# Projection tiles of one head pair alternated with scores and V products of the pair ahead

## The edit

The tiles of one pair (36, without z) and the score packs and V products of the pair ahead of it are issued in alternation, in 9 rounds of 36 slots: round 0 has tiles only, round 8 scores only. For this q, k and V get a second buffer, the exponentials 16 buffers instead of 4, the packs of a head are reordered (8 of group 0, then four times two of group 1 and one of group 2), and the V products of a head run in four passes, one for each quarter of the queries, into one of two banks, with all packs of that quarter behind one another. Scores have two banks, tiles three, the norm sums one. z of all pairs is made ahead of round 0 and its SiLU is kept in uT; GpSimd multiplies it into the reciprocal. The mask product of a pack is one instruction where its blocks have one width. x is written to DRAM at the end of layer 0 and read back during the last round, and w_out is loaded and gated in that round.

The diff, cut to its core (of the old loop the order of scores and V products is shown, the first lines; the other lines taken out can be read in the kernel above):

```diff
-            for h in range(2):
-                started = set()
-                for i in range(0, NPK, 2):
-                    pe_scores(e, hp, h, i)
-                    pe_scores(e, hp, h, i + 1)
-                    if i >= 2:
-                        pe_pv(e, hp, h, i - 2, started)
-                        pe_pv(e, hp, h, i - 1, started)
-                pe_pv(e, hp, h, NPK - 2, started)
-                pe_pv(e, hp, h, NPK - 1, started)
...
+PACKS = [(0, p) for p in packs_of(0)]
+for _r in range(4):
+    PACKS += [(1, p) for p in packs_of(1)[2 * _r:2 * _r + 2]] + [(2, packs_of(2)[_r])]
 NPK = len(PACKS)
+NP0 = 8
...
+UNITS = []
 for _g in range(3):
+    UNITS += [("v", _g, 0, 0), ("qk", _g, 0, 0), ("qk", _g, 0, 1), ("v", _g, 0, 1), ("qk", _g, 0, 2), ("qk", _g, 0, 3),
+              ("v", _g, 0, 2), ("qk", _g, 1, 0), ("v", _g, 0, 3), ("qk", _g, 1, 1), ("qk", _g, 1, 2), ("qk", _g, 1, 3)]
+NU = len(UNITS)
+QK_ORDER = [u for u in UNITS if u[0] == "qk"]
+V_ORDER = [u for u in UNITS if u[0] == "v"]
+VT_AT = {12 * _g + p: [4 * _g + b for b in bs] for _g in range(3) for p, bs in ((9, (0,)), (10, (1, 2)), (11, (3,)))}
+PV_LAG = 2
+NSLOT0, NSLOT1 = 10, 6
...
+def packs_at(it, u):
+    if it == 0:
+        return range(0)
+    n = 2 * NPK
+    return range(n * (it - 1) + u * n // NU, n * (it - 1) + (u + 1) * n // NU)
+def passes_behind(p):
+    p -= PV_LAG
+    if p < 0 or p % NPK < NP0 or (p % NPK - NP0) % 3 != 2:
+        return []
+    return [4 * (p // NPK) + (p % NPK - NP0) // 3]
...
+    zall = arena.alloc([8, 768], BF16)
...
+    PT = [arena.alloc([512], BF16) for _ in range(12)]
...
+    gsl = [arena.alloc([8, 384], BF16) for _ in range(3)]
+    Em = [arena.alloc([6, 256], BF16) for _ in range(2)]
+    qk_off = arena.off
+    qk = [[[arena.alloc([S], BF16) for _ in range(2)] for _ in range(3)]]
...
+    x1_d = nc.dram_tensor("x1_spill", [NT, 128, D], F32, kind="Internal").ap()
...
+        pe_z1(e, 0)
         pe_norm_t(e, 1, 3, xn1)
+        for t4 in range(1, 4):
+            pe_z1(e, t4)
+    def pe_z1(e, t4):
+        if t4 == 0:
+            e.wait_ge(d_zall[0], 16)
+            e.wait_ge(d_zall[1], 16)
+            e.wait_ge(s_t2, 32)
+        e.wait_ge(s_hTa, 16 + 8 * (t4 + 1))
+        for hp in range(8):
+            n = 8 * t4 + hp
+            if n >= 4:
+                e.wait_ge(s_z1, n - 3)
+            for dc in range(8):
+                w = zall[:, dc, hp * 128:(hp + 1) * 128] if hp < 6 else zall2[:, dc, (hp - 6) * 128:(hp - 5) * 128]
+                r = e.matmul(banks[2 + n % 4][:, :], lhsT=w, rhs=hT[:, dc, t4 * 512:(t4 + 1) * 512], start=(dc == 0),
+                             stop=(dc == 7))
+            r.then_inc(s_zp, 1)
...
+        for tt in range(NT):
+            e.wait_ge(s_x1, 2 * (tt + 1))
+            e.dma_start(out=x1_d[tt], in_=xs[:, tt, :]).then_inc(d_xst, 16)
...
+    def slot_of(p):
+        head, i = p // NPK, p % NPK
+        if i < NP0:
+            n = NP0 * head + i
+            return n % NSLOT0, 4 * ((n - NSLOT0) // NP0) + 3
+        n = (NPK - NP0) * head + i - NP0
+        return NSLOT0 + n % NSLOT1, (n - NSLOT1) // 3
+    def pe_unit(e, s):
+        hp, (kind, g, j, t) = unit_at(s)
+        bank = s % 3
+        if s == 0:
+            e.wait_ge(s_hTa, 48)
+        if s == 2:
+            e.wait_ge(s_z1, 32)
+        if s >= 3:
+            if qk_at(s - 3) is not None:
+                e.wait_ge(s_qk, qk_at(s - 3) + 1)
             else:
+                e.wait_ge(s_vcp, v_at(s - 3) + 1)
+        if s % 12 == 0:
+            e.wait_ge(d_w1[g], 16 * (hp + 1))
+        c0 = 256 if kind == "v" else 128 * j
+        for dc in range(8):
+            if dc == 4:
+                pe_norm(e, s - 1)
+            o, h = banks[bank][:, :], hT[:, dc, t * 512:(t + 1) * 512]
+            if g < 2:
+                o, h = blocked(o, g), h.rearrange("p (a k i) -> p a k i", a=4, i=(8, 32)[g])
+            r = e.matmul(o, lhsT=gsl[g][:, dc, c0:c0 + 128], rhs=h, start=(dc == 0), stop=(dc == 7))
+        r.then_inc(s_proj, 1)
+    def pe_norm(e, s):
+        n = qk_at(s)
+        if n is None:
             return
+        e.wait_ge(s_sq, n + 1)
+        if n >= 1:
+            e.wait_ge(s_ln, n)
+        e.matmul(banks[3][:, :], lhsT=bdones, rhs=sq2[n % 2][:, :], start=True, stop=True).then_inc(s_nrm, 1)
+    def pe_ring(e, r):
...
+        if r < 2:
+            e.wait_ge(s_z1, 32)
+        elif RING_ALL[r - 2][0] == "sc":
+            e.wait_ge(s_exp, RING_ALL[r - 2][1] + 1)
         else:
...
+    def pe_pv(e, a):
+        head, r4 = a // 4, a % 4
+        hp, h = head // 2, head % 2
+        acc = banks[6 + a % 2]
+        if a >= 2:
+            e.wait_ge(s_uT, a - 1)
+        else:
+            e.wait_ge(s_x1, 32)
+        if a % 8 == 0:
+            e.wait_ge(s_vst, 12 * (hp + 1))
+            e.wait_ge(s_von, 6)
+        e.wait_ge(s_msk, NPK * head + NP0 + 3 * r4 + 3)
+        first = True
+        for i in list(range(NP0)) + [NP0 + 3 * r4 + k for k in range(3)]:
+            g, pack = PACKS[i]
+            for kb, ncol, off in pack:
+                pt = PT[slot_of(NPK * head + i)[0]][:, off:off + ncol]
+                nb = ncol // 128
+                if g == 0:
+                    o = acc[:, :].rearrange("p (a k i) -> p k a i", a=4, i=8)[:, kb:kb + nb, :, :]
+                    m = pt.rearrange("p (k r a i) -> p r k a i", k=nb, r=4, a=4)[:, r4, :, :, :]
+                elif g == 1:
+                    o = acc[:, :].rearrange("p (a k i) -> p k a i", a=4, i=32)[:, kb % 4:kb % 4 + nb, :, :]
+                    m = pt.rearrange("p (k a i) -> p k a i", a=4, i=32)
                 else:
+                    o, m = acc[:, kb % 4 * 128:(kb % 4 + 1) * 128], pt
+                r = e.matmul(o, lhsT=Vt[hp % 2][g][:, kb, 64 * h:64 * h + 128], rhs=m, start=first, stop=False,
+                             skip_group_check=True)
+                first = False
+        r.then_inc(s_pv, 1)
...
+    def pe_layer1(e):
+        for s in range(NSLOTS):
+            if unit_at(s):
+                pe_unit(e, s)
+            else:
+                pe_norm(e, s - 1)
+            for p in packs_in(s):
+                pe_scores(e, p)
+                for a in passes_behind(p):
+                    pe_pv(e, a)
+            for v in vts_in(s):
+                pe_vt(e, v)
+        for a in passes_in(NSLOTS):
+            pe_pv(e, a)
...
+    def act_den(e, a):
+        nlo, dlo = (0, 64) if a // 4 % 2 == 0 else (64, 0)
+        r = rd[a % 2][nlo:nlo + 64, :]
+        e.wait_ge(s_pv, a + 1)
+        if a >= 2:
+            e.wait_ge(s_uT, a - 1)
+        e.activation(out=r, in_=banks[6 + a % 2][dlo:dlo + 64, :], func=AF.Ln).then_inc(s_lnd, 1)
+        e.wait_ge(s_lnd, a + 1)
+        e.activation(out=r, in_=r, func=AF.Exp, scale=-1.0).then_inc(s_rd, 1)
...
+        for s in range(NSLOTS + 2):
+            for p in packs_in(s - 1):
+                act_exp(e, p)
+            for a in passes_in(s - 1):
+                act_den(e, a)
+            act_rstd(e, s - 1)
+            act_square(e, s)
...
+        for s in range(NSLOTS + 4):
+            dve_v(e, s - 1)
+            for v in vts_in(s - 1):
+                dve_vst(e, v)
+            for p in packs_in(s - 1):
+                dve_mask(e, p)
+            dve_qk(e, s - 1)
+            for a in passes_in(s - 3):
+                dve_num(e, a)
+            if s in WOG_AT:
+                wog1_mul(e, 2 * WOG_AT.index(s), s_wog1)
...
+    def pool_rz(e, a):
+        hp, nlo, cs = a // 8, 64 * (a // 4 % 2), slice(a % 4 * 512, (a % 4 + 1) * 512)
+        r = rd[a % 2][nlo:nlo + 64, :]
+        if a > 0:
+            e.wait_ge(s_rz, a)
+        e.wait_ge(s_rd, a + 1)
+        e.tensor_tensor(out=r, in0=r, in1=uT[nlo:nlo + 64, hp, cs], op=ALU.mult).then_inc(s_rz, 1)
...
+        if len(set(widths)) == 1:
+            n, w = len(widths), widths[0]
+            a = pt[:, 0:n * w].rearrange("p (n w) -> p n w", n=n)
+            r = e.tensor_tensor(out=a, in0=a, in1=em[:, 0:w].unsqueeze(1).broadcast_to([128, n, w]), op=ALU.mult)
...
+    WOG_AT = [NU * 8 + i for i in (16, 20, 24, 28)]
...
+        e.wait_ge(s_sc1, 280)
+        for kc in range(6):
+            e.dma_start(out=stg1[kc], in_=wo1_d[kc * 128:(kc + 1) * 128, :]).then_inc(d_wo1[kc], 16)
+        e.wait_ge(s_proj, NU * 8)
+        for kc in range(6, 8):
+            e.dma_start(out=stg1[kc], in_=wo1_d[kc * 128:(kc + 1) * 128, :]).then_inc(d_wo1[kc], 16)
+        e.wait_ge(d_xst, 16 * NT)
+        for tt in range(NT):
+            if tt >= 10:
+                kc = tt - 10
+                e.wait_ge((s_wog1, s_wog1p)[kc % 2], kc // 2 + 1)
+            e.dma_start(out=xo[tt], in_=x1_d[tt]).then_inc(d_xr[tt], 16)
```

More of the change, by code:

```diff
@@ L169, in build @@
     csq = [arena.alloc([2, 512], BF16) for _ in range(2)]
+    keep = arena.off
+    arena.off = mark
+    zall2 = arena.alloc([8, 256], BF16)
+    arena.off = keep
     mark = arena.off
@@ L216, in build @@
     d_em = [sem(f"d_em{i}") for i in range(2)]
```

(199 more changed lines are left out.)

279 lines of the change are left out of this document (73 added, 206 removed).

## The program it belongs to

```python
DILATED_GROUPS = ((128, 1), (512, 4), (2048, 16))
def dilated_attention_mixer(h, w_in, q_norm, k_norm, w_out):
    proj = h @ w_in                        # 3 groups x (q, k, v) x 1024, and z: 1024
    qkv = proj[..., :N_GROUPS * 3 * D_ATTN].reshape(B, S, N_GROUPS, 3, N_HEADS_B, HEAD_DIM)
    z = proj[..., N_GROUPS * 3 * D_ATTN:]
    for g, (window, dilation) in enumerate(DILATED_GROUPS):
        q = rms_norm(qkv[:, :, g, 0], q_norm[g])
        k = rms_norm(qkv[:, :, g, 1], k_norm[g])
        v = qkv[:, :, g, 2]
        o, lse = dilated_window_group(q, k, v, window, dilation, slopes)   # causal, at most 129 keys
        outs.append(o); lses.append(lse)
    wts = jax.nn.softmax(jnp.stack(lses), axis=0)
    o = jnp.sum(wts[..., None] * jnp.stack(outs), axis=0)
    return (o * jax.nn.silu(z)) @ w_out
# each layer: x = x + gate(c) * Mixer(rms_norm(x) * (1 + scale(c)) + shift(c))
```

## The kernel as it stood

| what | value |
|---|---|
| time, median of 3 runs | 1724.41 us (1722.54 to 1789.19) |
| profiled execution: its time, its span | 1726.65 us, 1725.1 us |
| spans of the 8 cores | 1712.7 to 1725.1 us |
| mean granted clock of the cores | 0.815 to 0.820 of full speed |
| TensorE matmul busy | 1329.9 us (77%) |
| ScalarE busy | 809.4 us (47%) |
| VectorE busy | 677.4 us (39%) |
| GpSimd busy | 158.3 us (9%) |

### One profiled run, no edit

The page is one execution under the profiler, slowest core; times in us unless marked ns, Lnnn a source line. Parts: engine busy times, 40 slices in busy tenths (PEclk is TensorE's granted clock), DMA queues, the critical chain, the costliest instruction groups (busy, mean ns, idle before and its releaser), DMA issues.

```text
span 1725.1 us, 23990 instructions; the slowest of 8 cores (1712.7 to 1725.1 us)
## 1 busy us (share of the span) xinstructions
PE 1329.9 (77%) x7584; PEld 673.2 (39%) x7584; DVE 677.4 (39%) x1656; ACT 809.4 (47%) x1339; POOL 158.3 (9%) x151
## 2 busy tenths in 40 slices
PE   1335999883444599799799799799889889889749
PEld 0122454431122244444444444444444544534514
DVE  1030254312433143544544534534534544543543
ACT  3040111343444466565565565565665665565500
POOL 2011000015233200000000000000000000000020
PEclk9656999996767798599599599599599599599569
DMA  9838577533000022012011111111210210210033
GB/s 211 158 52 122 96 163 156 134 50 82 0 1 0 12 35 37 8 28 31 13 28 26 19 28 21 23 28 12 33 28 6 39 28 3 42 19 1 1 139 154
DMA packets 101832, 89.29 MB, mean 52 GB/s; under 512 B 51792, under 2 KB 85840, under 8 KB 101712
## 3 DMA queue, kind: packets, MB, share of 16 engines
q0 software_dynamic: 58608, 44.67, 18.5%
q1 hardware_dynamic: 43104, 43.10, 8.2%
HBM read 115.65 MB, written 16.78 MB: 77 GB/s over the span
## 4 chain that ended last, share of the span: by engine, by line
PE 66%; DMA 9%; DVE 8%; ACT 7%; issue 6%; POOL 2%; POOLq 0%; DVEq 0%; ACTq 0%; SPq 0%
PE bank L966 31%; PE bank L1015 7%; PE bank L989 7%; DMA arena<-ada_w 6%; PE bank L526 5%; PE bank L1213 3%; PE bank L705 3%; DVE arena L1158 3%; PE bank L973 3%; PE bank L555 2%; DMA arena<-w 2%; ACT arena L1063 1%; ACT arena L374 1%; DMA arena<-wo 1%; DVE arena L1134 1%
## 5 line engine op out<-in xcount | busy, mean ns | idle before, releaser
L966 PE MATMUL bank<-hT,arena 128*128 128x512 bf16 x2560 | 609.6, 388 | 1.4 <-ACT hT L417 1.4
L966 PEld LDWEIGHTS bank<-hT,arena 128*128 128x128 bf16 x2560 | 254.1, 100 | 310.4 <-issue 28.8
L1147 DVE TENSOR_TENSOR arena<-arena 128x256 bf16<-128x256 bf16 (+1 forms) x768 | 151.0, 258 | 194.1 <-ACT arena L1063 193.2
L1063 ACT ACTIVATE arena<-bank 128x512 bf16<-128x512 f32 x320 | 164.7, 570 | 124.7 <-PE bank L989 124.2
L1015 PE MATMUL bank<-arena 128*128 128x64 bf16 (+3 forms) x1536 | 154.8, 268 | 77.9 <-DVE arena L1158 53.7
L1089 ACT ACTIVATE arena<-bank 128x512 bf16<-128x512 f32 x192 | 113.9, 597 | 176.9 <-PE bank L966 152.3
L1122 DVE SCALAR_TENSOR_TENSOR arena<-bank,gq,arena 128x512 bf16<-128x512 f32 x96 | 72.1, 751 | 216.9 <-ACT arena L1053 216.9
L1015 PEld LDWEIGHTS bank<-arena 128*128 128x128 bf16 x1536 | 103.1, 126 | 134.5 <-issue 126.6
L989 PE MATMUL bank<-arena 64*128 64x256 bf16 (+1 forms) x768 | 143.0, 347 | 0.0
L1050 ACT ACTIVATE arena<-bank,epsb 128x512 f32<-128x512 f32 x192 | 131.4, 684 | 9.1 <-PE bank L973 9.1
L1053 ACT ACTIVATE arena<-arena 128x512 f32<-128x512 f32 x192 | 121.3, 632 | 17.9 <-ACT arena L1050 0.4
(11 more groups left out here) (95 smaller groups left out, 1142.0 us busy)
## 6 DMA issues: line engine op xcount, KB each, us to landing
arena<-w POOLq DMA_DIRECT2D x24, 768.0 KB, 9.1
arena<-ada_w POOLq DMA_DIRECT2D x6, 2048.0 KB, 31.7
xs<-x SPq DMA_DIRECT2D x16, 512.0 KB, 26.0
arena<-wo SPq DMA_DIRECT2D x16, 512.0 KB, 4.9
y<-xs SPq DMA_DIRECT2D x16, 512.0 KB, 2.6
arena<-w POOLq DMA_DIRECT2D x8, 512.0 KB, 8.5
arena<-w POOLq DMA_DIRECT2D x16, 256.0 KB, 5.8
u_bounce<-arena SPq DMA_DIRECT2D x8, 512.0 KB, 3.3
```

The source lines that it names most:

```text
L966: r = e.matmul(o, lhsT=w[:, dc, c0:c0 + 128], rhs=h, start=(dc == 0), stop=(dc == 7))
L1063: e.activation(out=PT[p % 4][:, 0:tot], in_=banks[4 + p % 4][:, 0:tot], func=AF.Exp).then_inc(s_exp, 1)
L1147: r = e.tensor_tensor(out=pt, in0=pt, in1=Em[hp % 2][:, h * 3 + g, 0:ncol], op=ALU.mult)
```

## Timing with the edit

Change in run time: -8.7%.

The kernel takes 1574.52 us (median of 4 runs, 1572.85 to 1576.32) against 1724.2 us before: a ratio of 0.9135, with a 95% interval of 0.9117 to 0.9153, 149.7 us less. The profiled execution's slowest core spans 1573.7 us (1725.1 before), and the mean granted clock of the cores is 0.900 to 0.911 (0.815 to 0.820 before).

What follows compares the result with a forecast made beforehand. TensorE was taken to set layer 1's pace, 93.4 us per pair above ScalarE's 78.4. Start 641, first round 78, seven mixed rounds 679, last round 40 and end 62 sum to 1500 us, between 1445 and 1585.

Steps and rivals of the forecast that it cites:

- Its mechanism: Layer 1 pairs: TensorE always has work, keeps its clock; 35.35 us of scores and V products become about 20 at 0.97.
- the end: After the last round: output matmuls 57.23 us and some 5 us of stores, 62 us; no wait for w_out.
- Seven mixed rounds at 97 us, 679 us: Layer 1 rounds with tiles and scores: 93.4 us of TensorE plus some stops, 97 us each, 679 us together.
- The last round, 40 us: Final round of layer 1, scores alone: the old 45 us score stretch less the stop between heads, 40 us.
- the struck stop: Old score stretch: the 6.71 us stop between the two heads, during accumulator evacuation, was expected to go.
- Start of the pairs 641 us: Before round 0: layer 1 starts at 596 us, z adds 55 us, some 10 in idle time; pairs start at 641.
- first round 78 us: First round of layer 1, without scores: 73.4 us of TensorE and some stops, 78 us.
- The way to a slower kernel: Mixed rounds: many small stops leave the clock at 0.55, a round 165 us, whole about 2040 us; chance 0.04 slower.

## Review

### Why the prediction was right, and which terms of its sum were off

The prediction was 1500 us, between 1445 and 1585; 1574.52 us lies inside, at its upper end. Its mechanism was right: TensorE, which stopped at the change between the tile stretch of a pair and its score stretch (scores and V products) and between heads, is given tiles to do there, and it then keeps its clock. All its terms but the end (62 us against 61.1) came out too short, so no large error hid another.

**The main cause.** The alternation leaves TensorE no long stop in layer 1, so that scores and V products run at full clock in the shadow of the tiles: one mixed round takes 103 us at a granted clock of 1.00, where before a pair took 131.1 us (7 of them z), its score stretch at 0.55. With every other part of the change kept and only the alternation taken away, the kernel took 1802.29 us, 78 more than before the change. And the kernel before, with its stops merely filled by matmuls without use, took 1651.72 us: that is 72.6 us by the clock, with no wait removed, against 149.7 us by the whole change.

Of the granted clock the rows show two levels, 0.5 and 1.0, that is 1.2 and 2.4 GHz. In the kernel before it fell in the score stretch, behind a stop of 2.4 us ahead of the first V product, and stayed down through the 6.7 us stop between the heads until the tiles came. Its rows, the timeline of TensorE and then two windows, the stop between the heads and what follows it:

```profile
1072.59 0.88 PE L1015 MATMUL bank<-arena 128*128 128x64 bf16 x16 [2.37 <-DVE arena L1147]
...
1074.01 1.03 PE L1015 MATMUL bank<-arena 128*128 128x64 bf16 x16
```

```profile
1089.00:1097.00 8.00, 1.69 (x8) 0.88 (x6) 5.37 (x11) 6.78 (x12) 0.00 (x0) 0.50 0.00 1
1097.00:1114.00 17.00, 16.36 (x137) 10.85 (x138) 9.13 (x46) 8.17 (x16) 0.00 (x0) 0.50 0.01 1
```

The Trainium skill, page "TensorE: Matmul & The Clock Gate", section "HAM oscillation — how this bites in real kernels", describes this with waits for DMA: a wait between bursts of matmuls sends the clock back to half, so that the next burst starts slowly. The traces agree, with waits for VectorE in place of DMA: 0.55 with the stops and 1.00 with them filled.

**The other parts.** Loading and gating w_out early is worth 14.7 us net: with it put back to the end the kernel took 1589.17 us. 149.7 - 72.6 - 14.7 leaves 62 us. If the clock is worth the same in both kernels, which no run shows, that is what the alternation gives beyond the clock (the stops that are now used) together with the smaller parts and less what the last round costs; it is a difference of runs and was not run alone. Of z, made ahead of the rounds, the rows show a small gain: 47.7 us there against 8 x 6.92 = 55 us before. Writing x to DRAM and reading it back cost nothing that the trace shows on the chain: the output matmuls ran through in 57.26 us. The Trainium skill, page "Perfetto Trace Analysis", section "Optimization Strategy", says that a kernel whose most contended engine changes from stretch to stretch may gain by interleaving them. Here TensorE was the busiest engine in both stretches (80.28 of 86 us and 35.35 of 45 us); what differed was its clock and its stops, and interleaving made 103 us of 131, 7 of them z.

**The terms that were off**, 74 us in all:

- *Seven mixed rounds at 97 us, 679 us.* They took 719.5 us, 102.8 each, 41 us more. The forecast gave a round 93.4 us of TensorE's work (73.4 of tiles, 20 of scores and V products at full clock) and 3.6 us of stops; over the seven rounds the work is 96.0 us on average and the stops 6.8. A tile takes 1.83 us from its start to that of the scores behind it (1000.52 to 1002.35 us in the timeline of the changed kernel), where a tile among tiles took 6.92 / 4 = 1.73; 36 times 0.1 us would be 3.6 us a round, an estimate from these rows that covers the added work. The stops are named by the waits of TensorE in the seven mixed rounds of the changed kernel (who waits, for whom: us, times, longest):

```profile
PE bank L1107 <- ACT arena L1197: 27.3, 21, 1.4
PE bank L1120 <- DVE arena L1257: 15.2, 7, 2.6
```

  The transposes of V wait in the two score banks for an exponential (3.9 us a round), and the first pack of a round waits for the last q and k of the round before (2.2 us a round): the new order put these two waits there.
- *The last round, 40 us.* It took 67.3 us to the first output matmul, the one term that was simply wrong. The forecast took the old score stretch and struck its stop. But the old order ran two packs of V products for each two packs of scores. The new one runs the V products of a quarter of the queries at the end of their packs, and the chain pass, denominator on ScalarE, exponential, mask, next pass is hidden only while there are tiles. In the kernel without the alternation, where no tile and no w_out product stands beside it, this stretch took 56.4 us at a clock of 0.54 against 45 us at 0.55 in the old order: 11 of the 27 us are the new order. The products of w_out cost 4.8 us, the wait from the last pass to the output matmuls 4.0 us, and 5 us are the struck stop, in whose place others came; for the last 2 us there is no run. Issuing the denominators one slot later shortened the chain from 5.34 to 4.12 us a pass and the round by 3.4 us; four score banks instead of two left it at 5.34 us. Filled with matmuls without use the round took 67.0 us, but the filling itself then held TensorE, so what the clock is worth there stays open.
- *Start of the pairs 641 us, first round 78 us, end 62 us.* They were 644.1, 81.7 and 61.1 us.

The way to a slower kernel, that small stops leave the clock low, came only once in the seven mixed rounds of this core, where the stops are 1.4 us (transposes) and 2.6 us (first pack) at the longest. Behind the longest one, at 1139.75 us, a tile took 2.79 us instead of 1.90 and the clock was back at 1.00 by 1145 us; the round that holds it:

```profile
1137.00:1241.00 104.00, 96.88 (x647) 44.16 (x647) 50.69 (x106) 72.73 (x128) 12.59 (x12) 0.98 0.18 27
```

It did come in the last round: the clock fell in a stop of 3.9 us at its start, and the round as a whole stands at 0.52.

### What to carry to other kernels

When one stretch is bound by TensorE at full clock and the next stands at half clock with stops, look at the granted clock of each before counting the stops: filling them, even with useless matmuls, shows in one run how much of the cost is clock. Alternate the two stretches tile by tile, and count what the alternation leaves without a partner, the first and the last round, as stretches of their own. A chain that tiles hide comes back in full where there are no tiles.

### What the runs showed of the hardware

416 matmuls added to the kernel before made it 72.6 us faster: its score stretches ran at a granted clock of 1.00 instead of 0.55.

The length of a stop alone did not tell whether the clock fell. In the kernel before it fell behind a stop of 2.37 us; in the changed kernel it stayed at 1.00 behind six stops of 1.70 to 2.21 us ahead of the first pack of a mixed round and fell behind the seventh, of 2.57 us; in the last round filled with matmuls it fell behind a stop of 1.82 us.

The mask product of 128 x 512 takes 0.41 us on VectorE, but next to w_out products on GpSimd two of them took 4.45 us. Timeline of the changed kernel, VectorE and GpSimd at the same time, with two masks in the clear behind it:

```profile
1484.22 4.45 DVE L1271 TENSOR_TENSOR arena<-arena 128x512 bf16<-128x512 bf16 x2
1488.59 1.21 DVE L1343 TENSOR_TENSOR arena<-arena,gate_rep 128x1024 bf16<-128x1024 f32 x1
1489.73 0.41 DVE L1271 TENSOR_TENSOR arena<-arena 128x512 bf16<-128x512 bf16 x1
...
1490.40 0.41 DVE L1271 TENSOR_TENSOR arena<-arena 128x512 bf16<-128x512 bf16 x1
```

```profile
1483.34 5.04 POOL L1343 TENSOR_TENSOR arena<-arena,gate_rep 128x1024 bf16<-128x1024 f32 x2 [0.27 <-POOL arena L1305]
```

TensorE stopped for 3.89 us ahead of the next pass; 1.21 us of it VectorE spent on a w_out product of its own. With the w_out products moved behind the last pass, the same two masks took 0.74 us together and the round was 4.8 us shorter:

```profile
1478.54 0.74 DVE L1271 TENSOR_TENSOR arena<-arena 128x512 bf16<-128x512 bf16 x2
```

The Trainium skill, page "SBUF — State Buffer", section "Who interferes with whom", says that a VectorE instruction with two SBUF inputs contends with a GpSimd instruction that reads SBUF, because its second input comes through an interface that both share; the rows agree.
